# A hybrid decoder layer on eight cores: fp32 transposes in the state-space stage, first-attention loads moved, attention blocks interleaved

### What is the reference?

```python
h = rms_norm(x, norm1_g); proj = h @ w_in          # q | k | v | u | two gates
q, k = rope_partial(q), rope_partial(k)
attn_out = sliding-window softmax(q k^T, sinks) v  # blocks of 128 queries, 256 keys
bu = B_bar u;  h = associative_scan(lambda_bar, bu);  y = Re(C h) + D u
z = gelu(y);  ssm_out = z * sigmoid(z @ w_glu + b_glu)
merged = sigmoid(g1) * (attn_out @ w_branch_attn) + sigmoid(g2) * (ssm_out @ w_branch_ssm)
x = x + merged @ w_out
x = x + (silu(h2 @ w_ffn_gate) * (h2 @ w_ffn_up)) @ w_ffn_down    # h2 = rms_norm(x, norm2_g)
y = rms_norm(x, norm_f_g)                          # also: last k, v and the states
```

### Which lines change?

- **x steps.** PE transposes the loaded fp32 rows themselves, as two halves of four pieces into banks 6 and 7 (before: eight bf16 pieces into one of the two, alternating). ACT copies both halves to bf16, and DVE takes the second half in steps 15 to 22 (`ON_DVE`). DVE only inverts the root (`root_inverse`); the factor is applied by ACT in `u_out` as `scale`. So the large DVE operation of each step is gone.
- **Order.** `B` at steps 11, 15, 19, 23 (9, 12, 15, 18 before), `V(0, q)` at 24, 27, 30, 33 (21, 23, 26, 29), `K` at 29, 32 and two behind `V(1, 0)` and `V(1, 1)` (20, 23, 26, 29).
- **Loads of the first attention.** A region at the end of the arena (`AHEAD`) holds `xs_f`, `wqk`, the masks and sinks; POOL issues their loads in the state-space block, when `kd` is written, and the 16 sample rows have a buffer of their own (`xsm`).
- **Casts.** 8 in the state-space block, 14 after `TT`, 10 in the first attention, 4 before M, 14 inside F of tile 0 (`LATE_CASTS`). They are counted in groups of four: a group starts when the group before it has landed, and SP waits for whole groups. The copies `kws_o`, `vws_o` move from before M to the end of F of tile 1.
- **First attention.** `scores(j + 1)` goes ahead of `p_turn(j)`; DVE and ACT follow; the transposes of the samples' keys (`kst`) go behind the four blocks; `p_turn` gets banks of its own.

```diff
+        AHEAD = ARW - 7168 - 281
...
+        apos["o"] = AHEAD
+        assert end_kept <= AHEAD, end_kept
+        mkn = carve([128, 256], BF16); mk0 = carve([128, 256], BF16)
+        smask = carve([128, 16]); sk8 = carve([128, 8]); sk8s = carve([128, 1])
+        xs_f = [carve([128, D]) for _ in range(4)]
+        wqk = carve([128, 8, 768], BF16)
...
+        ON_DVE = range(15, 23)
...
-            if x in (21, 23, 26, 29):
-                order.append(("V", 0, (21, 23, 26, 29).index(x)))
+            if x in (11, 15, 19, 23):
+                order.append(("B", (11, 15, 19, 23).index(x)))
+            if x in (24, 27, 30, 33):
+                order.append(("V", 0, (24, 27, 30, 33).index(x)))
...
-            if x in (20, 23, 26, 29):
-                order.append(("K", (20, 23, 26, 29).index(x)))
-        order += [("uTo", 4), ("uTo", 5), ("uTo", 6), ("uTo", 7)]
-        order += [("V", 1, 0), ("V", 1, 1), ("usT", 0), ("V", 1, 2), ("V", 1, 3)]
+            if x in (29, 32):
+                order.append(("K", (29, 32).index(x)))
+        order += [("usT", 0), ("uTo", 4), ("uTo", 5), ("uTo", 6), ("uTo", 7)]
+        order += [("V", 1, 0), ("K", 2), ("V", 1, 1), ("K", 3), ("V", 1, 2), ("V", 1, 3)]
...
-                bank.take(("xt", step[1]), 6 + step[1] % 2)
+                bank.take(("xt", step[1], 0), 6); bank.take(("xt", step[1], 1), 7)
...
-                    e.wait_ge(S["xn"], x - 4)
+                    ps_full(e, ("xt", x - 5, 1))
+                    e.wait_ge(S["sq"], x - 4)
...
-            e.wait_ge(S["xn"], SMP + 1)
-            ps_full(e, ("xt", SMP))
+            e.wait_ge(S["sq"], SMP + 1)
+            ps_full(e, ("xt", SMP, 1))
             kdv = kd.rearrange("q (g h) f -> h (q g) f", h=16)
             for k in range(8):
                 e.dma_start(out=TT[k * 16:(k + 1) * 16, :, :], in_=kdv[:, :, k * 16:k * 16 + 256]).then_inc(S["tt_in"], 16)
...
-            def norm(x):
+            def root_inverse(x):
                 rows = rows_of(x)
                 ss = ssv[x % 4]
                 e.wait_ge(S["rms"], x + 1)
                 e.reciprocal(out=ss[0:rows, :], in_=ss[0:rows, :]).then_inc(S["rinv"], 1)
-                e.wait_ge(S["rinv"], x + 1)
-                if x >= 2:
-                    ps_full(e, ("xt", x - 2))
-                    e.wait_ge(S["xn"], x - 1)
-                e.tensor_scalar(out=xnb[x % 2][0:rows, :], in0=xst[x % 5][0:rows, :], scalar1=ss[0:rows, 0:1], scalar2=None, op0=ALU.mult).then_inc(S["xn"], 1)
...
+                e.wait_ge(S["rinv"], x + 1)
+                ss = ssv[x % 4][0:rows, 0:1]
...
-                    e.activation(out=U[:, :, k, :], in_=ps.rearrange("p (g h) -> p g h", h=16), func=AF.Copy).then_inc(S["u"], 1)
+                    e.activation(out=U[:, :, k, :], in_=ps.rearrange("p (g h) -> p g h", h=16), func=AF.Copy, scale=ss).then_inc(S["u"], 1)
...
-                pt = ps_open(e, ("xt", x)).bitcast(BF16)
-                if x == 0:
-                    e.wait_ge(S["const_in"], 48)
-                e.wait_ge(S["xn"], x + 1)
-                for kc in range(8):
-                    ins = e.transpose(out=pt[:, kc * 128:kc * 128 + rows], in_=xnb[x % 2][0:rows, kc * 128:(kc + 1) * 128], identity=identb[0:rows, 0:rows])
-                ins.then_inc(ps_sem(("xt", x)), 1)
+                for h in range(2):
+                    ps = ps_open(e, ("xt", x, h))
+                    if x == 0 and h == 0:
+                        e.wait_ge(S["const_in"], 48)
+                    e.wait_ge(S["x_in%d" % (x % 5)], 16 * (x // 5 + 1))
+                    for k in range(4):
+                        kc = 4 * h + k
+                        ins = e.transpose(out=ps[:, k * 128:k * 128 + rows], in_=xst[x % 5][0:rows, kc * 128:(kc + 1) * 128], identity=identf[0:rows, 0:rows])
+                    ins.then_inc(ps_sem(("xt", x, h)), 1)
...
-            e.wait_ge(S["cast%d" % (n // 2 - 2)], 32)
+            if n % 4 == 0:
+                e.wait_ge(S["cast%d" % (n // 4 - 1)], 64)
             cast(e, n); cast(e, n + 1)
...
-            cast(e, 0); cast(e, 1); cast(e, 2); cast(e, 3)
             for q in range(1, 4):
+                if q == 3:
+                    e.wait_ge(S["wkv_s"], 8)
+                    e.memset(US, 0.0).then_inc(S["us0"], 1)
                 b_part(q)
-                cast(e, 2 + 2 * q); cast(e, 3 + 2 * q)
...
-                cast(e, 10 + 2 * q); cast(e, 11 + 2 * q)
-            ps_full(e, ("V", 0, 3))
-            e.memset(US, 0.0).then_inc(S["us0"], 1)
+                cast(e, 2 * q); cast(e, 2 * q + 1)
...
+            e.wait_ge(S["u"], u_no(SMP) + 1)
+            e.wait_ge(S["sq"], SMP + 1)
+            e.wait_ge(S["kv0_out"], 2)
+            e.wait_ge(S["phasor0"], 2)
+            e.wait_ge(S["wd"], 8)
+            e.wait_ge(S["disc_act"], 5)
+            e.wait_ge(S["disc"], mark.disc_end)
+            e.wait_ge(S["bdiag"], 2)
+            e.wait_ge(S["kd_out"], 16)
+            for j in range(4):
+                e.dma_start(out=xs_f[j], in_=xo[j * 128:j * 128 + 128, :].rearrange("(c s) d -> s c d", s=16)).then_inc(S["xa_in%d" % j], 16)
+            e.dma_start(out=wqk, in_=w_qkv).then_inc(S["wqk_in"], 16)
             e.wait_ge(S["tt_in"], 128)
-            for n in range(18, 34, 2):
+            for n in range(8, 22, 2):
...
+        plan_s(0)
         for j in range(4):
-            plan_s(j)
-            if j == 0:
-                dense(("kst", 0)); dense(("kst", 1))
-            plan_pt(j)
+            if j < 3:
+                plan_s(j + 1)
+            dense(("PT", j, 0)); dense(("PT", j, 1))
             dense(("AV", j))
+        dense(("kst", 0)); dense(("kst", 1))
...
-                    e.wait_ge(S["cast%d" % (n // 2)], 32)
+                    e.wait_ge(S["cast%d" % (n // 4)], 64 if n < 48 else 32)
...
+        LATE_CASTS = [(36, 38), (40, 42), (44, 46), (48,)]
...
+            e.dma_start(out=xsm[0:NS, :], in_=xs).then_inc(S["xsm_in"], 16)
             e.dma_start(out=KSb[0:112, :, :], in_=kwin[:, 1:113, :].rearrange("b j e -> j b e")).then_inc(S["smp_ld"], 16)
             e.dma_start(out=VSb[0:112, :, :], in_=vwin[:, 1:113, :].rearrange("b j e -> j b e")).then_inc(S["smp_ld"], 16)
             e.dma_start(out=KSb[112:127, :, :], in_=kwin[:, 113:128, :].rearrange("b j e -> j b e")).then_inc(S["smp_ld"], 16)
             e.dma_start(out=VSb[112:127, :, :], in_=vwin[:, 113:128, :].rearrange("b j e -> j b e")).then_inc(S["smp_ld"], 16)
-            x_load((0, 4))
+            paced_casts(e, 22)
...
-            for i in range(4):
-                row_norm(i, 0)
-                row_norm(i, 1)
-            e.dma_start(out=kws_o[:, 0:127, :], in_=kwin[:, 1:128, :]).then_inc(S["win_out"], 16)
-            e.dma_start(out=vws_o[:, 0:127, :], in_=vwin[:, 1:128, :]).then_inc(S["win_out"], 16)
+            for j in range(4):
+                row_norm(j, 0)
+                row_norm(j, 1)
+                paced_casts(e, 24 + 2 * j)
...
-            for n in range(34, 50, 2):
-                paced_casts(e, n)
+            paced_casts(e, 32); paced_casts(e, 34)
...
+                        if ti == 0:
+                            for n in LATE_CASTS[i]:
+                                paced_casts(e, n)
+                if ti == 1:
+                    e.dma_start(out=kws_o[:, 0:127, :], in_=kwin[:, 1:128, :]).then_inc(S["win_out"], 16)
+                    e.dma_start(out=vws_o[:, 0:127, :], in_=vwin[:, 1:128, :]).then_inc(S["win_out"], 16)
...
+            row_max(0, 0)
+            row_max(0, 1)
             for j in range(4):
-                row_max(j, 0)
-                row_max(j, 1)
                 row_den(j, 0)
+                if j < 3:
+                    row_max(j + 1, 0)
                 row_den(j, 1)
+                if j < 3:
+                    row_max(j + 1, 1)
                 attn_out(j)
...
                 exps(j, 0)
+                if j:
+                    pt_out(j - 1)
                 exps(j, 1)
-                pt_out(j)
+            pt_out(3)
...
+            scores(0)
             for j in range(4):
-                scores(j)
-                if j == 0:
-                    e.wait_ge(S["smp_ld"], 96)
-                    for hb in range(2):
-                        pt = pt_open(e, ("kst", hb))
-                        for bb in range(8):
-                            ins = e.transpose(out=pt[:, bb * 128:(bb + 1) * 128], in_=KSb[:, hb * 8 + bb, :], identity=identb[:])
-                        ins.then_inc(ps_sem(("kst", hb)), 1)
+                if j < 3:
+                    scores(j + 1)
                 p_turn(j)
                 weighted(j)```

Three places in the order. First POOL's queue from the end of the state-space block into the main block. The names are DMA targets and sources (`wcast<-wst` is a cast, `arena<-xo` a tile of x rows); the two branches are the barrier. Before:

```order
L1156 DMA arena<-w_glu 128x2048
L1104 DMA wcast<-wst 16x16384 x16
L1161 UNCONDITIONAL_BRANCH
L2107 UNCONDITIONAL_BRANCH
```

228 lines of the change are left out of this document (129 added, 99 removed).

### What does the profiler show before the change?

One profiled execution on the slowest core, in us unless ns is written; L12 is line 12 of the kernel. 1 busy time (PEld: TensorE's weight loads), 2 busy tenths in 40 slices (PEclk: granted clock), 3 DMA queues, 4 the chain that ended last, 5 costly groups with the idle time before them and its releaser, 6 DMA issues.

```text
span 1409.5 us, 21202 instructions; the slowest of 8 cores (1392.5 to 1409.5 us)
## 1 busy us (share of the span) xinstructions
PE 1023.3 (73%) x6398; PEld 558.0 (40%) x6486; DVE 709.1 (50%) x1350; ACT 517.6 (37%) x1067; POOL 238.2 (17%) x201
## 2 busy tenths in 40 slices
PE   2456646554043364199999999999999998969994
PEld 1234323332021131044444454444454446738841
DVE  5875487784122232055554556545556645434444
ACT  4346545234134332054522454323365403332202
POOL 0546954010102301001210101110002101000000
PEclk9778778767575577599999999999999999999997
DMA  7556763998940199962434943345723335614422
GB/s 233 109 101 138 147 105 66 105 118 101 235 69 1 30 199 119 158 195 91 135 121 169 271 128 120 120 135 186 232 95 120 120 135 187 203 61 150 144 83 61
DMA packets 56588, 186.64 MB, mean 132 GB/s; under 512 B 12160, under 2 KB 18464, under 8 KB 55296
## 3 DMA queue, kind: packets, MB, share of 16 engines
q1 hardware_dynamic: 42944, 128.86, 29.8%
q0 software_dynamic: 13536, 56.43, 24.5%
HBM read 204.85 MB, written 37.03 MB: 172 GB/s over the span
## 4 chain that ended last, share of the span: by engine, by line
PE 45%; DVE 8%; ACT 6%; issue 5%; DMA 5%; another core or an unknown queue 3%; POOL 2%; DVEq 0%; ACTq 0%; POOLq 0%; SPq 0%
PE ps L2011 12%; PE ps L2031 11%; PE ps L1976 10%; PE ps L1989 3%; PE vv L1910 3%; ACT arena L1773 2%; POOL arena L1379 2%; DVE arena L1511 2%; DMA arena<-wcast 2%; DMA arena<-xo 2%; DVE arena L1522 1%; PE vv L1929 1%; DMA arena<-xs 1%; ACT arena L1856 1%
## 5 line engine op out<-in xcount | busy, mean ns | idle before, releaser
L2011 PE MATMUL ps<-arena 128*128 128x512 bf16 (+1 forms) x1730 | 313.1, 339 | 2.3 <-ACT arena L1817 0.7
L2011 PEld LDWEIGHTS ps<-arena 128*128 128x128 bf16 x1760 | 171.3, 99 | 131.8 <-issue 4.6
L1976 PE MATMUL ps<-arena 128*128 128x512 bf16 (+1 forms) x792 | 153.2, 350 | 57.5 <-DMA arena<-wcast 49.8
L2031 PE MATMUL ps<-arena 128*128 128x512 bf16 (+1 forms) x734 | 162.2, 379 | 0.8 <-issue 0.2
L1976 PEld LDWEIGHTS ps<-arena 128*128 128x128 bf16 x800 | 80.1, 101 | 125.2 <-issue 68.3
L1842 ACT ACTIVATE arena<-ps 128x512 f32<-128x512 f32 (+1 forms) x110 | 56.6, 514 | 169.2 <-PE ps L2011 155.5
L1646 DVE SCALAR_TENSOR_TENSOR arena<-ps,arena 128x512 f32<-128x512 f32 (+1 forms) x102 | 70.5, 691 | 90.6 <-PE ps L2031 87.5
L1379 POOL TENSOR_TENSOR arena<-arena 128x1024 bf16<-128x1024 f32 x32 | 60.6, 1895 | 305.4 <-DVE arena L1524 305.4
L2031 PEld LDWEIGHTS ps<-arena 128*128 128x128 bf16 (+1 forms) x748 | 72.0, 97 | 90.3 <-issue 4.7
L1618 DVE SCALAR_TENSOR_TENSOR arena<-arena,ps 128x512 f32<-128x512 f32 (+1 forms) x110 | 64.4, 585 | 84.9 <-ACT arena L1842 82.5
L925 PE MATMUL ps<-identb,arena 128*128 128x128 bf16 (+1 forms) x272 | 25.9, 252 | 106.0 <-DVE arena L478 106.0
(11 more groups left out here) (239 smaller groups left out, 1522.7 us busy)
## 6 DMA issues: line engine op xcount, KB each, us to landing
arena<-wcast SPq DMA_DIRECT2D x192, 512.0 KB, 4.3
...
```

What stands on the lines that cost most here:

```text
L1976: ins = e.matmul(ps[:, 0:n], lhsT=w[:, kc, dc], rhs=x[:, kc, c0:c0 + n], start=(kc == 0), stop=(kc == nk - 1))
L2011: ins = e.matmul(ps[:, 0:n], lhsT=w[:, kc, ff * 128:(ff + 1) * 128], rhs=h2T[:, kc, lc:lc + n], start=(kc == 0), stop=(kc == 7))
L2031: ins = e.matmul(ps[0:rows, :], lhsT=hT[:, fgp * 8 + kc, j * 128:j * 128 + rows], rhs=wd[kc // 4][:, kc % 4, :], start=(kc == 0), stop=(kc ...
```

### How fast was the old version?

| | before |
|---|---|
| median of 3 runs | 1413.23 us (1412.72 to 1414.36) |
| profiled execution | 1411.22 us, its slowest core's span 1409.5 us |
| spans of the eight cores | 1392.5 to 1409.5 us |
| busy: PE / DVE / ACT / POOL | 1023.3 / 709.1 / 517.6 / 238.2 us |
| DMA moved | 186.64 MB, mean 132 GB/s |
| granted PE clock | 0.57 to 0.85 in stretches of 50 to 100 us before 600 us, 0.98 after |

### Faster or slower?

The kernel now needs 7.3% less time.

The changed kernel took 1310.71 us (median of four runs, 1305.94 to 1311.88), 0.9267 of the time of the kernel before (95% interval 0.9237 to 0.9296). Forecast were 1308 and a range of 1270 to 1345. Some executions of any kernel show a lower granted clock on one die and take longer; all times and ratios here are of the others. e1 to e4 ran on one chip, e6 to e8, b1 and b5 on a second, n1, c1 and b4 on a third.

The account below looks back on a forecast made before the run. Before 774 us it saw DVE's norm, DMA, an engine chain and late weights as limits, with casts setting the state-space block's end. Terms -24 - 32 - 10 - 53 + 15 = -104 against 1411.2 gave 1308, range 1270 to 1345.

Parts of the forecast that it names:

- Barrier, -24 forecast: Start to barrier: the barrier moves from 352 to 327 or 328 us, minus 24, with ends 0 and 40.
- `K(3)`, copies and the store of `kd`, about 8: State-space block: last step before the gather, about 8 us, so that the gather starts at 219.
- the barrier at 327 or 328: End of the state-space block: `TT` at 260, then twelve landed casts, 62.8 us, and three drains of 1 to 2.
- That casts and not the steps set the block's end: State-space block: x steps end some 50 us earlier, but the casts behind `TT` limit the barrier's gain to 24.
- Loads, -32 forecast: Barrier to first projection: x tiles and `w_qkv` loaded ahead, 20 us instead of 52, with ends 10 and 40.
- First attention, -10: First attention: blocks 13 us apart instead of 16.5, minus 10, with ends +10 and minus 18.
- M, -53: M of tile 0: 38.3 us plus 3 for clock and 6 for ninth weight, 47 instead of 100; ends 30 and 62.
- four to six casts ... instead of sixteen: M of tile 0: fewer casts in flight at its start was the ground for its minus 53.
- F and Dn, +15: Tile 0: fourteen late casts stall F about 10 us and Dn's start 5; ends 0 and 40.
- rival C: F of tile 0: the stall moves there from M, fourteen casts lose 54 us instead of 15: 1347, chance 0.12.
- Rival D: F and M: loads get an equal share of time beside casts, weights are never late: 1287, chance 0.13.
- A, the serial step,: x steps: transposes, copies, projection, result and square run one after another, 8.8 us a step: 1430, chance 0.03.

Follow-up runs that it names:

- e1: Changed kernel with each cast pair from 20 on issued one place later, leaving twelve casts behind `TT` instead of fourteen: 1297.21 us, ratio 0.92.
- e4: Changed kernel with `K` at steps 25, 28 and 32 and one behind the first `V` of the own half: 1290.21 us, ratio 0.9151.
- e6: e2 with casts paced in pairs, as in the kernel before, instead of groups of four: 1353.65 us.
- e8: Changed kernel with the first attention back to one block after the other on PE, DVE and ACT: 1310.13 us, ratio 0.9292.
- b1: Changed kernel with e4's `K` order, casts moved off the store of `kd`, `w_glu` behind its landing, ten casts behind `TT`: 1277.57 us, ratio 0.9057.
- b5: b4 with four more casts inside the x steps and all later casts moved up by four: 1256.8 us, ratio 0.8931.
- n1: Changed kernel with DVE's norm put back as work nobody reads, the transposes waiting for it: 1345.27 us, ratio 0.9538.
- c1: The changed kernel itself, unedited, run again beside n1 on the same chip: 1301.8 us, ratio 0.9223.
- b4: b1 with casts spread further: four behind the barrier, others behind the attention blocks, four in O: 1266.16 us, ratio 0.8973.
- e7: Changed kernel with the last two casts of `c_part` and the load of `w_glu` issued behind the landing of `kd`: 1301.5 us.
- e2: Changed kernel with the fourteen casts of F of tile 0 put back ahead of M, in groups of four: 1310.21 us.

### Why was the prediction right, and where not?

- **Barrier, -24 forecast, -10.7 measured.** The term that was mis-sized. Three of its steps held: `V(0, 0)` reached DVE at 133 (130 forecast), the own units ended at 258 (258), `TT` took 39 us from the gather's issue (41). Two failed. "`K(3)`, copies and the store of `kd`, about 8": K(3) came at 209, 2 earlier than counted, but from there to the gather it took 18.6, since the store took 15.4 beside two casts and `w_glu`; the gather went out 9 late (e7 shows the cause, and that clearing it alone wins nothing). And "the barrier at 327 or 328" counted twelve landed casts and forgot that the last pair must land as well, +10 (e1); the twelve took 63.8, 4 less than counted with their drains. On the other seven cores they took 56 to 62, and from `TT` to the barrier it was 68 to 72 against 67 forecast: there the missing pair was nearly made up, and the barrier came at 328 to 337. Part of the miss is that core 6 had the latest barrier of the eight.
- **What held the barrier before.** It came 15 to 21 us behind the last pair on the eight cores. I had read SP's wait for `him` as the reason, and its trace puts both within 1 us: the last cast landed at 350.0, 15.8 us after its issue, `him` at 350.2 and the last state store at 350.7, SP's first instruction behind the barrier at 351.7. In e6, with two pairs under way as before, the stores landed 3 to 13 us ahead of the last cast, and the barrier still came 1.4 us behind that cast. So getting the stores out early, as the forecast did, could not by itself have won more than 1 us.
- **That casts and not the steps set the block's end** was half of it. The steps still move it one for one through the gather (n1); so does the chain of K (e4). The casts add 68 to 75 us behind `TT`.
- **Loads, -32 forecast, -37.5 measured.** The sample rows landed 6.3 us after their issue, not 15.5; from there to the first projection it took 7.7, not 4. No run puts these loads back behind the barrier: the gain is read from the two traces, and so is its price, a gather of 39 us instead of 24.9.
- **First attention, -10 and -12.4.** Blocks 12.3 us apart where 13 were forecast; in e8 the order alone is worth 11 to 15. The samples' round trip did not delay the first `row_norm`.
- **M, -53 and -52.9: right number, wrong reason.** The step that failed said "four to six casts ... instead of sixteen". By e2 eighteen casts cost 17 us, by e6 the same eighteen, paced in pairs, bring the 100 back. The groups of four, which I listed and priced only for F ("refills it in part"), are what M gained from. The sum was lucky as well: 38.3 was 7 too short (M of tile 1 takes 45.2), and the 9 added for clock and ninth weight measured 2.3, with 1.9 of waiting for weights.
- **F and Dn, +15 and +11.6.** The ring covered all three groups in F; the whole loss came at the start of Dn. That rival C (54) did not come I put down to the same drain; e2 and e6 show it for M, and no run paces the casts of F in pairs. Rival D (no stall) did not come either, as the share beside casts stayed at 10.6%. "DMA: Bandwidth & Descriptors" of the Trainium skill, section "Queues, rings and completion order", says that the queues take turns by the packet. The counts in F, 90 and 93, agree; as in the earlier trace rows the turn is even in packets and not in time.
- **A, the serial step,** did not come: 34 steps took 162 us, 4.8 each, ACT busy for 117 of them.

That the sum hit so closely was luck: a barrier 13 us late met loads, attention and Dn that were together 11 us better, and M's term was right for a reason that was not.
